# Straight-line expert and FFN programs, spread modulation sums and a head norm in two parts, in a two-layer decoder trunk

### What is the reference?

```python
for layer in range(2):
    mod = silu(c) @ w_mod[layer] + b_mod[layer]            # 1024 -> 6 x 1024
    shift1, scale1, gate1, shift2, scale2, gate2 = split(mod, 6)
    h = x * (1 + scale1) + shift1
    z = h @ w_in                                           # 1024 -> 2470
    # 6 heads of softmax attention with forget gates | gated convolution | 6 heads of latent
    # attention (q, kv normalised, then q = . @ w_uq, kv = . @ w_ukv, rotary parts)
    o = concat([o_fox (384), o_conv (256), o_mla (384)])
    y = rms_norm_per_64_wide_head(o) * head_g @ w_o
    x = layer_norm(alpha * x + (1 + gate1) * y)
    h = x * (1 + scale2) + shift2
    if layer == 0: y = (silu(h @ wg) * (h @ wu)) @ wd      # inner width 2816
    else: y = top-2-of-8 experts, each the same form       # inner width 3584, rows by router
    x = layer_norm(alpha * x + (1 + gate2) * y)
```

### What was edited?

The kernel's arithmetic stays. In parts:

- **Experts.** On ScalarE and VectorE the loop over experts is written out, and the tree has three forms (128, 256, 512 rows) instead of seven; TensorE and SyncE keep theirs. The loops over groups inside `narrow_act`, `narrow_dve`, `swi_pe`, `swi_act`, `swi_dve` and the FFN's loads are written out too (those of `narrow_pe`, `wide_*` are not). The copy of the first row block is moved behind the branch, common to all forms, into Y0, which GpSimd stores (`y_first`), written-out loop on GpSimd included, two experts later in its order; further blocks go to YT and out by ScalarE's queue (`y_more`). TensorE turns the last block first.
- **Modulation sums.** Two sums behind each unit's subtraction instead of eight behind four; four buffers MODW instead of two.
- **Heads.** Cast and subtraction of one unit behind each head, for both attentions; ScalarE's and VectorE's head loops are written out.
- **Norm.** The eight left heads (six of g=0 and two of the convolution) are squared, summed and normalised behind the attention with g=0, the rest behind g=1. Four groups of transposes go in `close`, ahead of the last block's product of the last head; then TensorE multiplies two units, turns the other four groups, and goes on. Columns of the second half of the output come first (w_o's loads likewise), and head pairs go in the order O_PAIR.

```diff
-        modw_ready = [sem("modw_ready0"), sem("modw_ready1")]
+        modw_ready = [sem(f"modw_ready{i}") for i in range(4)]
+        MODW_AT = {}
+        for m in range(2 * DC, 12 * DC):
+            slot = m % 2 if 6 <= m // DC < 8 else m % 4
+            earlier = [n for n in MODW_AT if MODW_AT[n][0] == slot]
+            MODW_AT[m] = slot, len(earlier) + 1, max(earlier, default=2 * DC - 1)
...
-                eng.wait_ge(modw_used, m - 1)
-                eng.dma_start(MODW[m % 2][:, :], w_mod[l, :, k, s * D:(s + 1) * D]).then_inc(modw_ready[m % 2], 16)
+                slot, _, earlier = MODW_AT[m]
+                eng.wait_ge(modw_used, earlier + 1)
+                if slot == 3:
+                    eng.wait_ge(te_l, TE["h1", l] + 8)
+                eng.dma_start(MODW[slot][:, :], w_mod[l, :, k, s * D:(s + 1) * D]).then_inc(modw_ready[slot], 16)
...
-        def mod_sum(eng, q):
-
-            eng.wait_ge(macc_init[q % 2], 16 * (q // 2 + 1))
-            for k in range(DC):
+        def mod_sum(eng, q, ks=range(DC)):
+
+            if 0 in ks:
+                eng.wait_ge(macc_init[q % 2], 16 * (q // 2 + 1))
+            for k in ks:
                 m = 8 * q + k
                 if q < 2:
...
+                    rows = MODW[slot]
...
+            eng.wait_ge(A["oev"], ATT(l, part) + HEADS)
+            eng.wait_ge(conv_done, l + 1)
+            dst, h0, c0 = (CN, 0, 12) if part == 0 else (OSQ, 6, 14)
+            for i in range(TC):
+                eng.activation(dst[:, i, 0:384], OA[:, i, h0:h0 + 6, :].rearrange("p h d -> p (h d)"), ACT.Square)
+                eng.activation(dst[:, i, 384:512], OA[:, i, c0:c0 + 2, :].rearrange("p h d -> p (h d)"),
+                               ACT.Square).then_inc(osq, 1)
...
+                eng.wait_ge(osq, 4 * q + i + 1)
+                eng.tensor_reduce(SS[:, 1, 16 * i + 8 * part:16 * i + 8 * part + 8],
+                                  src[:, i, 0:512].rearrange("p (h d) -> p h d", d=HD), AX.X, ADD).then_inc(on_sum, 1)
+
...
+            eng.wait_ge(on_sqrt, q + 1)
+            eng.reciprocal(rs, rs).then_inc(on_rd, 1)
+            eng.wait_ge(on_rd, q + 1)
+            for i in range(TC):
+                for h, o, n in ((h0, 0, 6), (c0, 6, 2)):
+                    ins = eng.tensor_tensor(OA[:, i, h:h + n, :], OA[:, i, h:h + n, :],
+                                            SS[:, 1, 16 * i + 8 * part + o:16 * i + 8 * part + o + n].unsqueeze(2)
+                                            .to_broadcast([P, n, HD]), MUL)
+                ins.then_inc(on_done, 1)
...
+                if last:
+                    close()
                 att_pv(eng, hb, h, 3, p, w)
...
-            head(b, 0, first=True)
-            with eng.Fori(0, 2) as it:
-                head(b + 1 + 2 * it, 1)
-                head(b + 2 + 2 * it, 0)
-            head(b + 5, 1, last=True)
-
...
+            for h in range(HEADS):
+                head(b + h, h % 2, last=h == HEADS - 1, first=h == 0)
+                between(h)
+
...
             kev(b, 0)
-            head(b, 0, 0, first=True)
-            with eng.Fori(0, 2) as it:
-                head(b + 1 + 2 * it, 1 + 2 * it, 1)
-                head(b + 2 + 2 * it, 2 + 2 * it, 0)
-            head(b + 5, 5, 1, last=True)
+            for h in range(HEADS):
+                head(b + h, h, h % 2, last=h == HEADS - 1, first=h == 0)
+                between(h)
+            close()
             take(b + 5, 5, 1)
...
-            with eng.Fori(1, sw.G) as g:
+            for g in range(1, sw.G):
                 gate_up(g, lambda j: sw.unit(g, j), False)
...
@@ -989,7 +1046,8 @@
             for j in range(2, 4):
                 rest_unit(eng, *sw.last(j))
             low_h(sw.G - 1)
-            block_split(eng, sw.e + 1)
+            if sw.e < NE - 1:
+                block_split(eng, sw.e + 1)
...
-                by_width(eng, count, body, widths[at:], 2 if at == 1 else (len(widths) - at) // 2)
+                rest = widths[at:]
+                by_width(eng, count, body, rest, max(1, len(rest) // (2 if at > 1 else 3)))
...
-            with eng.If(e < NE - 1):
-                for j in range(AHEAD):
-                    part(eng, SWI_BASE[1] + j, EXP_D * (e + 1))
+            for j in range(AHEAD if e < NE - 1 else 0):
+                part(eng, SWI_BASE[1] + j, EXP_D * (e + 1))
...
+        def expert_forms(eng, e, engine_body):
+            count = eng.value_load(CNT[0:1, e:e + 1], min_val=0, max_val=T)
+            sw = Exp(SWI_BASE[1], e)
+            by_width(eng, count, lambda N: engine_body(sw, e, N), [P, 2 * P, T])
+
+        def y_copy(eng, e, sb, h):
+
+            r = TC - 1 - sb
+            eng.wait_ge(y_t, 4 * e + r + 1)
+            if e:
+                eng.wait_ge(y_more if sb else y_first, 16 * e)
+            dst = YT[:, sb - 1, h * 512:(h + 1) * 512] if sb else Y0[:, 0, h * 512:(h + 1) * 512]
+            src = PS[:, 4 + sb % 2 * 2 + h, :]
+            (eng.tensor_copy(dst, src) if h else eng.copy(dst, src)).then_inc(y_outv if h else y_out, 1)
+
+        def y_skip(eng, e, n, done):
+
+            eng.wait_ge(done, 4 * e + 4)
+            eng.sem_inc(done, n)
...
-                for half in range(2):
+                for half in (1, 0):
                     for u in range(4):
-                        if l == 0 and half == 1 and u == 2:
+                        if l == 0 and half == 0 and u == 2:
...
-                        load(sp, b + 24 + 4 * half + u, 0, w_o[l, :, O_CHUNKS[u], half * 512:(half + 1) * 512], 2, 512)
+                        load(sp, b + 28 - 4 * half + u, 0, w_o[l, :, 2 * u:2 * u + 2, half * 512:(half + 1) * 512], 2, 512)
...
+                if e == NE:
+                    pool.wait_ge(te_t, TE_X + PER_E * NE)
+                    pool.dma_start(XG[0:1, 0:1, 0:8], xv[0:1, 0:1, 0:8]).then_inc(rows_in, 16)
+                if e >= 2:
+                    pool.wait_ge(y_out, 4 * (e - 2) + 8)
+                    pool.wait_ge(y_outv, 4 * (e - 2) + 8)
+                    pool.dma_start(xv[:, 4 * (e - 2):4 * (e - 2) + 1, :], Y0[:, :, :]).then_inc(y_first, 16)
...
-                for j in range(4):
-                    round_unit(act, b + 20 + j, 0, 2 * UP_COLS[j])
-                att_act(act, l, 0)
+                att_act(act, l, 0, lambda h: round_unit(act, b + 20 + h, 0, 2 * UP_COLS[h]) if h < 4 else None)
+                heads_square(act, l, 0)
+                heads_sqrt(act, l, 0)
...
-                for n in range(24, 30):
-                    round_unit(act, b + n, 0)
-                att_act(act, l, 1)
-
...
+                att_act(act, l, 1, lambda h: round_unit(act, b + 24 + h, 0))
+
+                def scale_heads(ks):
+                    for k in ks:
+                        te_scale(act, TE["o", l] + k, 0, k % 4, T, VCOL[:, 8 + 8 * l + k:8 + 8 * l + k + 1])
+                scale_heads(range(2))
+                heads_square(act, l, 1)
+                scale_heads(range(2, 4))
+                heads_sqrt(act, l, 1)
+                scale_heads(range(4, 8))
...
+                if N == P:
+                    y_skip(act, e, 3, y_out)
+                    act.sem_inc(y_more, 16)
+                    return
+                if N < T:
+                    y_skip(act, e, 2, y_out)
+                more = range((N - 1) // P, 0, -1)
+                for sb in more:
+                    y_copy(act, e, sb, 0)
+                act.wait_ge(y_out, 4 * e + 7)
+                act.wait_ge(y_outv, 4 * e + 7)
                 yv = ybuf.rearrange("(b p) d -> p b d", p=P)
-                act.dma_start(yv[:, ds(4 * e, blocks), :], yt[:, 0:blocks, :]).then_inc(y_st, 16)
-            expert(act, body)
+                act.dma_start(yv[:, 4 * e + 1:4 * e + 1 + len(more), :], YT[:, 0:len(more), :]).then_inc(y_more, 16)
+
+            for e in range(NE):
+                expert_forms(act, e, body)
+                y_copy(act, e, 0, 0)
 
...
-                    for q in MOD_WHEN[l, c]:
-                        mod_sum(dv, q)
+                        for q in MOD_WHEN[l, c]:
+                            mod_sum(dv, q, range(2 * u, 2 * u + 2))
...
+                att_dve(dv, l, 1, lambda h: rest_unit(dv, b + 24 + h, 0))
+                split_heads(range(2))
+                heads_sum(dv, l, 1)
+                split_heads(range(2, 4))
+                heads_norm(dv, l, 1)
+                split_heads(range(4, 8))
...
+                if N == P:
+                    y_skip(dv, e, 3, y_outv)
+                    return
+                if N < T:
+                    y_skip(dv, e, 2, y_outv)
+                for sb in range((N - 1) // P, 0, -1):
+                    y_copy(dv, e, sb, 1)
+
+            dv.sem_inc(y_outv, 4)
+            for e in range(NE):
+                expert_forms(dv, e, body)
+                y_copy(dv, e, 0, 1)
...
+                def heads_turn(ks):
+                    for k in ks:
+                        te_transposes(pe, TE["o", l] + k, k % 4,
```

(52 more changed lines are left out.)

159 lines of the change are left out of this document (72 added, 87 removed).

### What does the profiler show before the change?

One profiled execution on the slowest core, in us unless ns is written; L12 is line 12 of the kernel. 1 busy time (PEld: TensorE's weight loads), 2 busy tenths in 40 slices (PEclk: granted clock), 3 DMA queues, 4 the chain that ended last, 5 costly groups with the idle time before them and its releaser, 6 DMA issues. The chain is left out here.

```text
span 2859.2 us, 36159 instructions
## 1 busy us (share of the span) xinstructions
PE 2417.9 (85%) x12114; PEld 2054.6 (72%) x12115; DVE 1661.1 (58%) x1864; ACT 1218.4 (43%) x1638; POOL 279.7 (10%) x283
## 2 busy tenths in 40 slices
PE   4878689999968786859898969977999996989892
PEld 4667568777756675648686869976999885868681
DVE  5544656644375446549797945543333334979795
ACT  2234422222131255337686744432222223868682
POOL 1130018500002300010000000000000000000004
PEclk9988889999989898879999989987999997999996
DMA  7646114432126401059898956652333324989893
GB/s 283 217 125 246 43 59 148 154 95 88 59 90 206 121 30 59 30 200 375 300 377 313 370 190 195 195 171 61 100 106 104 102 88 145 373 300 376 293 378 127
DMA packets 231571, 521.34 MB, mean 182 GB/s; under 512 B 18060, under 2 KB 43762, under 8 KB 231408
## 3 DMA queue, kind: packets, MB, share of 16 engines
q1 hardware_dynamic: 211248, 448.47, 45.7%
q0 software_dynamic: 18496, 64.80, 7.1%
q10 hardware_dynamic: 1664, 6.29, 0.6%
HBM read 488.05 MB, written 29.36 MB: 181 GB/s over the span
## 5 line engine op out<-in xcount | busy, mean ns | idle before, releaser
L191 DVE TENSOR_TENSOR WL<-RAW,WH 128x1024 fp32r<-128x1024 f32 (+1 forms) x802 | 993.2, 1262 | 582.2 <-ACT WH L185 552.7
L185 ACT CAST WH<-RAW 128x1024 fp32r<-128x1024 f32 (+1 forms) x802 | 826.3, 1051 | 811.1 <-PE PS L1028 273.8
L873 PE MATMUL PS<-WH,HTH 128*128 128x512 f32 x672 | 272.1, 405 | 61.2 <-DVE WL L191 42.6
L1028 PE MATMUL PS<-HTH,WH 128*128 128x224 f32 (+1 forms) x896 | 290.9, 325 | 14.1 <-DVE HTL L224 6.2
L1028 PE MATMUL PS<-HTH,WL 128*128 128x224 f32 (+1 forms) x896 | 289.7, 323 | 0.0
L1028 PE MATMUL PS<-HTL,WH 128*128 128x224 f32 (+1 forms) x896 | 289.5, 323 | 0.0
L873 PE MATMUL PS<-WH,HTL 128*128 128x512 f32 x672 | 267.3, 398 | 0.0
L873 PE MATMUL PS<-WL,HTH 128*128 128x512 f32 x672 | 267.2, 398 | 0.0
L873 PEld LDWEIGHTS PS<-WH,HTH 128*128 128x128 f32 x672 | 129.7, 193 | 90.4 <-DVE WL L191 46.8
L1028 PEld LDWEIGHTS PS<-HTH,WH 128*128 128x128 f32 x896 | 172.4, 192 | 24.6 <-issue 17.0
L1028 PEld LDWEIGHTS PS<-HTH,WL 128*128 128x128 f32 x896 | 172.5, 193 | 7.5
(11 more groups left out here) (276 smaller groups left out, 4248.6 us busy)
## 6 DMA issues: line engine op xcount, KB each, us to landing
RAW<-in_exp_w_gate SPq DMA_DIRECT2D x224, 512.0 KB, 5.3
RAW<-in_exp_w_up SPq DMA_DIRECT2D x224, 512.0 KB, 5.2
RAW<-in_exp_w_down SPq DMA_DIRECT2D x224, 512.0 KB, 5.0
MODW<-in_w_mod POOLq DMA_DIRECT2D x80, 512.0 KB, 4.2
RAW<-in_w_in SPq DMA_DIRECT2D x32, 512.0 KB, 5.1
expert_rows<-ZERO SPq DMA_DIRECT2D x4, 4096.0 KB, 28.1
RAW<-in_ffn_w_gate SPq DMA_DIRECT2D x22, 512.0 KB, 3.9
RAW<-in_ffn_w_up SPq DMA_DIRECT2D x22, 512.0 KB, 3.8
```

What stands on the lines that cost most here:

```text
L185: eng.copy(WH[s][:, 0:n], RAW[s][:, 0:n]).then_inc(rounded, 1)
L191: eng.tensor_tensor(WL[s][:, 0:n], RAW[s][:, 0:n], WH[s][:, 0:n].bitcast(fp32), SUB).then_inc(split, 1)
L873: ins = eng.matmul(PS[:, w, :], xt[:, k, 0:P], wt[s][:, kk * 512:(kk + 1) * 512], start=(k == 0 and j == 0), stop=(k == DC - 1 and j == 2))
L1028: ins = eng.matmul(o, wt[s][:, f:f + P], xt[:, k, 0:N], start=(k == 0 and j == 0 and (not small or fc % 2 == 0)), stop=(k == DC - 1 and j ...
```

### How fast was the old version?

| | |
|---|---|
| time, median of 3 runs | 2861.69 us (2854.57, 2861.69, 2865.99) |
| profiled execution | 2860.84 us, span 2859.2 us |
| mean granted TensorE clock | 0.918 of full |
| instructions | 36159 |
| PE busy | 2417.9 us, 85% |
| PEld busy | 2054.6 us, 72% |
| DVE busy | 1661.1 us, 58% |
| ACT busy | 1218.4 us, 43% |
| POOL busy | 279.7 us, 10% |
| DMA | 521.34 MB, mean 182 GB/s |

### What was expected?

TensorE was taken as the bound inside nearly all stages, so edits pay only where it stops. Terms -32 - 2.5 - 15.5 - 4.5 + 24 - 9 - 25 = -64.5 took 2860.8 to 2796 us; forecast range 2780 to 2812, with rivals 2764 to 2840.

### Did it help?

Run time went down by 2.5%.

| | before | after |
|---|---|---|
| median | 2861.38 us (2854.57 to 2865.99, 4 runs) | 2790.68 us (2787.28 to 2792.89, 4 runs) |
| ratio | | 0.9754 (95%: 0.9731 to 0.9776) |
| profiled execution, span | 2859.2 us | 2791.1 us |

What follows compares the result with a forecast made beforehand.

Steps and rivals of the forecast that it cites:

- rival 2: Turns between narrow experts vanish: the branch takes 3 us and TensorE never waits; 2777 us, chance 0.12.
- rival 3: Heads cost more, each affected step +3 us, and the output projection gives back only 8 a layer; 2829 us, chance 0.12.
- Turns between narrow experts: Four turns, 42.6 us of TensorE waits for weight splits: one branch instead of two leaves 13.4; with clock, -32 us.
- copy 0.63; from the loop's first instruction to the table load 1.06; table load to TensorE 3.65: Narrow turn, after the branch ends at 1522.8: these times put TensorE's start at 1528.1, 1529.4 with another table load.
- VectorE has the same single branch and is no later: Narrow turn: VectorE was taken not to delay it beyond ScalarE's branch; gap of 4.2 us taken.
- Wide turns: Turns into wide experts: 5 us off TensorE's 22.4 us wait for scaled rows, bounds 0 and 10.
- Sums: Input projections: modulation sums end before TensorE's last matmul, waits of 8.3 and 5.4 us go; -15.5 us, bounds -5 and -20.
- Casts between heads: Attention: +1.5 us a step, +24 in all; casts gone ahead of the second attention give -9.
- 331.7, KT copy to 332.4: Attention head: VectorE's output ends at 331.7 and KT's copy follows to 332.4, making a step 8.7 us instead of 7.3.
- rival 4: Pauses drop the clock in the heads; if all 16 charged steps run at half clock, +82: 2878 us, chance 0.05.
- Norm in two parts: Head norm and output projection: 55.9 us against 68.5 per layer, -25 in all, bounds -8 and -17 each.
- Rival 5: Narrow code needs a fetch for every page under full DMA load, costing up to 100 us in six experts; chance 0.05.

Runs made afterwards that it cites:

- experiment 3: Against the changed kernel: first-row-block copy back inside each form ahead of the branch, 2794.06 us; then also its store back on ScalarE's queue, 2819.10 us.
- The pair of runs: Changed kernel with casts and subtractions back ahead of the attentions, norm split, 2734.00 us; against experts, FFN and sums changed alone, 2771.36 us.

### Why was the prediction right in the sum, and where it was wrong?

- **Total.** 2796 forecast, 2790.7 measured, in the range and on the forecast side. The heads were 27 us dearer, the turns 24 and the sums 7 us cheaper than forecast, and that cancelled: the stages were wrong by 27 us one way and 31 the other, so that the sum fell within 6 us is luck. In words of the rivals: the turns all but vanished as in rival 2, though the branch took 5.5 us and not the 3 that rival 2 supposes, and the heads cost what rival 3 puts, with a part of 4.
- **Turns between narrow experts** (-32 forecast, -44.1): the mechanism held, the term was mis-sized. ScalarE's branch took 5.5 us of the 5.9 put for it. The step that failed is "copy 0.63; from the loop's first instruction to the table load 1.06; table load to TensorE 3.65": I carried the table load and the loop's start over into a program that has neither. In their place the next cast stood 0.8 us behind the copy's start, and TensorE started 4.1 us behind the copy's start instead of 5.3; the gap was 1.4 us, not 4.2 (the middle of 1528.1 and 1529.4, less 1524.4, is 4.4; the sum lost 0.2 there). A second step failed too, "VectorE has the same single branch and is no later": VectorE branched 1.6 us later and sets what is left of the gap. And the sum has no price for taking the store off; by experiment 3 it was half of what the turns had waited. The jump over the two unused forms took 5.5 us. By the rule of the Trainium skill (Runtime: NRT & Kernel Launch, Instruction fetch mechanics), that a taken branch out of the loaded pages must fetch first, the trace agrees: the queue that loads instructions has two packets in the 10 us from 1494 to 1504, both inside this jump and VectorE's, which overlap.
- **Wide turns** (-5, -16.6): the same step. The scaled rows of the first wide expert waited for two branches, a loop start and a table load, and the copy's store; TensorE's 18.85 us there became 8.83.
- **Wide forms of 256 and 512** (+1.5 inside): +1.3, right.
- **Sums** (-15.5, -22.5): "two sums behind each unit ... ends before TensorE's last matmul" put the gain down to the spread. The second pair of buffers gives all of it, by ending VectorE's waits for loads; the spread isn't needed beside it, and without it gives about half. I had not looked at what VectorE waited for between the sums, 43 us in each projection, only at what TensorE waited for.
- **FFN** (-4.5, -4.4): right.
- **Casts between heads** (+15 net, and 8 of the norm's term; +49.7 for all four attentions): the wait for the cast and the subtraction came where and as long as forecast (the subtraction began 3.8 us behind the start of KT's copy, lasted 1.2 us, and from the masks to the output it took 3.6). Two steps failed. "331.7, KT copy to 332.4" let the copy follow the output at once; K's transposes stand behind a product that waits for this output, and that is the 1.17 us of idle time (the copy at 323.00 in the kernel before has the same): +2.4 a head with a full unit, not +1.5; with the unit of 512 columns it was 8.67 - 7.25 = +1.4. And half clock was left to rival 4, "once more than about 13 of the 16 steps": it came in about six heads (12.3, 12.3 and 11.67 a layer instead of 9.64), 2 x (2.7 + 2.7 + 2.0) = 15 us of the 49.7, an estimate by these rows (no head of the first attention shows a full unit at full clock, and the kernel before had one head of 12.3 itself). Another 6 us of the 49.7 are the transposes that the norm's term moved there (3.00 us in layer 0). The rival's condition was for the total to end above the kernel before; I should have priced a part of it.
- **Norm in two parts** (-33 without the 8; -30.6 by stages): right in place and nearly in size; the 2.9 us pause is there, and the stage has clock 0.94. The pair of runs gives 32 with the moved transposes in it and no casts between the heads, for which the forecast's terms make -33 + 5 = -28.
- **Rival 5** (fetches in straight code) fell for ScalarE and VectorE: the middle of a narrow expert is at TensorE busy 80.00 of 80 us.

```profile
1400.00:1480.00 80.00, 80.00 (x361) 65.69 (x360) 75.33 (x68) 64.94 (x68) 0.00 (x0) 1.00 1.02 383
```

### What carries over to other kernels?

Work slipped into another engine's idle time must stand at the idle time, not at the loop's seam: the same subtraction, with its wait for the cast, cost 2.4 us a head in front of the masks and nothing between the output and the copy of KT, where VectorE had been waiting anyway. Before a turn, ask what the branching engine has to wait for first; taking a store (with its wait for another engine) off its queue was worth 20 us of waits in four turns, as much as the rest of the expert edit together. Then look at every engine that the turn needs: with ScalarE out of the way VectorE set the gap. And where a change makes two edits for one gain, as spread and buffers, run each alone: one of them may do all of it, and a part of a change that looks good in the sum can be a net loss.

### What I had not expected of the hardware

- ScalarE's table loads, 1.28 us each, belong to the program's shape: with the expert loop and seven forms 15 ran from 1260 to 2745 us, and with the loop over experts written out and three forms none, though the functions called are the same. With the group loops back, none ran either.
- A cast of 1.05 us on ScalarE between the last PTS copy and the next exponential, once the subtraction was out of the way, lengthened a head by nothing (at full clock 7.13 us with it, 7.12 with no casts there).
- Heads with longer pauses and heads at half clock came together. With TensorE busy 7.1 of 9.64 us, three heads ran at full clock and the one behind them at 0.56; with it busy 6.73 of 7.23 us, in the kernel before, and 6.86 of 7.13 us with the subtraction moved, heads ran at clock 1.00 to the end of the attention. That the pauses are the cause is argued and was not tried apart from the casts' place.

```profile
1026.54:1033.77 7.23, 6.73 (x48) 5.46 (x47) 4.23 (x12) 4.11 (x14) 0.76 (x2) 1.00 0.00 0
```
```profile
970.80:977.93 7.13, 6.86 (x49) 5.48 (x47) 5.37 (x13) 4.65 (x15) 0.00 (x0) 1.00 0.19 51
```

- Writing out TensorE's loop over experts saved 7 us behind the two wide experts and lost about 4 in the narrow ones and the turn out of them, so the far branches of 5 and 6 us that were taken off gave back little.
